# One product of 35 rows per output chunk for mean and shift, with zeroed rows at partitions 3 to 31, in a decoder layer on one core

### Which function is being tuned?

```
ada = c @ w_ada + b_ada;  sh1, sc1, g1, sh2, sc2, g2 = split(ada)
u   = x * (1 + sc1) + sh1
proj = u @ w_in ... pool branch, conv branch, gates ... @ w_o
x   = layernorm(ALPHA * x + g1 * mixed, ln1_g, ln1_b)
u2  = x * (1 + sc2) + sh2
h   = square(relu(u2 @ w_ff1 + b_ff1))           # 2048 -> 8192
x   = layernorm(ALPHA * x + g2 * (h @ w_ff2 + b_ff2), ln2_g, ln2_b)
```

### Which lines change?

The diff without the renamings that follow from it:

```diff
+ROWS = 35
@@ tables and statistics @@
-        row_f = [ada_raw[0:3, i, :] for i in range(AR)]
-        row_r = [overlay(f"row_r{i}", [P, US], F32R, at_ada + i * US * 4)[0:3, :] for i in range(AR)]
-        table_d, stat_d, stat_nd, stat_nl = (mask[0:3, i:i + 1] for i in range(4))
+        row_f = ada_raw[0:ROWS, 0, :]
+        row_r = overlay("row_r", [P, US], F32R, at_ada)[0:ROWS, :]
+        table_one, table_d, stat_d, stat_l = (mask[:, i:i + 1] for i in range(4))
+        g_part, b_part = slice(0, 3), slice(32, 35)
+        stat_r = overlay("stat_r", [P, PROMPT], F32R, at_c)[0:ROWS, :]
@@ SP @@
             for j in range(1, 4):
                 load_ff1(0, 1, j)
-            sp.wait_ge(ada_used, gap_used(GAP_ADA - 1))
+            sp.wait_ge(stat_zero, 1)
             for i, name in enumerate(("ln2_g", "ln2_b")):
-                for r in range(3):
-                    sp.dma_start(ada_raw[r:r + 1, i, :], a[name]).then_inc(rows_landed, 16)
+                for r in range(32 * i, 32 * i + 3):
+                    sp.dma_start(ada_raw[r:r + 1, 0, :], a[name]).then_inc(rows_landed, 16)
@@ POOL, behind res_ready @@
+            pool.wait_ge(mask_ready, 1)
+            pool.wait_ge(adat_ready, G_ALL)
+            nc.gpsimd.memset(ada_raw[:, 0, :], 0.0)
+            nc.gpsimd.memset(stat_r.bitcast(F32), 0.0)
+            pool.drain().then_inc(stat_zero, 1)
+            pool.wait_ge(rows_landed, 6 * 16)
+            for c in range(4):
...
+            r.then_inc(rows_ready, 1)
+
             pool.wait_ge(part_done, done(U_FF + 3 * 32 + 15))
             nc.gpsimd.memset(sum_x, 0.0).then_inc(sum_zeroed, 1)
-
-            for i in range(AR):
-                for c in range(4):
...
-            r.then_inc(rows_ready, 1)
@@ DVE, start of the program @@
-            (6 operations on mask, 2 drains)
+            (11 operations on mask, 6 drains)
@@ PE, last stage @@
-            def less_mean(k):
-            def add_shift(k):
+            def finish_y(k):
                 t, c = y_part[k]
-                mm(y_bank[k], std_r[:, t * P:(t + 1) * P], row_r[1][:, c * UC:(c + 1) * UC],
+                mm(y_bank[k], stat_r[:, t * P:(t + 1) * P], row_r[:, c * UC:(c + 1) * UC],
                    start=False, stop=True).then_inc(y_psum, 1)
...
-            pe.wait_ge(rows_ready, 1)
-            pe.wait_ge(off_rows, 1)
-            for k in range(3):
-                less_mean(k)
             pe.wait_ge(ln_std, 2)
             for t in range(2):
                 r = mm(ps_ada[:, t:t + 1], rstd[0:1, t * P:(t + 1) * P], ident[0:1, 0:1], start=True, stop=True)
             r.then_inc(col_psum, 1)
-            pe.wait_ge(std_rows, 1)
-            for k in range(3):
-                add_shift(k)
-            for k in range(3, 7):
-                less_mean(k)
-                add_shift(k)
+            pe.wait_ge(rows_ready, 1)
+            pe.wait_ge(stat_rows, 1)
+            for k in range(4):
+                finish_y(k)
             pe.wait_ge(col_ready, 1)
             put_y(7)
-            less_mean(7)
-            add_shift(7)
+            for k in range(4, 8):
+                finish_y(k)
```

More of the change, by code:

```diff
@@ L158, in build_layer @@
         ada = sb("ada", [P, 6 * NT, SEQS])
+        at_c = here()
         c_t = sb("c_t", [P, NT, C_AT + 32])
@@ L191, in build_layer @@
         alpha_b = G[:, NT + 10, NT * (SEQS + 1):NT * (SEQS + 1) + NT]
-        row_f = [ada_raw[0:3, i, :] for i in range(AR)]
-        row_r = [overlay(f"row_r{i}", [P, US], F32R, at_ada + i * US * 4)[0:3, :] for i in range(AR)]
-        row_hi = overlay("row_hi", [P, UC], F32R, at_row)[0:3, :]
-        table_d, stat_d, stat_nd, stat_nl = (mask[0:3, i:i + 1] for i in range(4))
-        off_hi, off_r, std_hi, std_r = (Gr[0:3, NT + i, 0:PROMPT] for i in (4, 6, 11, 15))
-        off_t, std_t = G[0:3, NT + 5, 0:PROMPT], G[0:3, NT + 13, 0:PROMPT]
+        row_f = ada_raw[0:ROWS, 0, :]
+        row_r = overlay("row_r", [P, US], F32R, at_ada)[0:ROWS, :]
+        row_hi = overlay("row_hi", [P, UC], F32R, at_row)[0:ROWS, :]
+        table_one, table_d, stat_d, stat_l = (mask[:, i:i + 1] for i in range(4))
+        g_part, b_part = slice(0, 3), slice(32, 35)
+        stat_r = overlay("stat_r", [P, PROMPT], F32R, at_c)[0:ROWS, :]
+        stat_hi, stat_t = Gr[:, NT + 4, 0:PROMPT], G[:, NT + 5, 0:PROMPT]
         y_rows = G[:, NT + 7, 0:NS * NT]
@@ L255, in build_layer @@
         mask_ready, rows_landed, rows_ready = sem("mask_ready"), sem("rows_landed"), sem("rows_ready")
-        off_ready, off_parts, off_rows, std_part, std_rows = (
-            sem("off_ready"), sem("off_parts"), sem("off_rows"), sem("std_part"), sem("std_rows"))
+        off_ready, off_parts, std_part, stat_zero, stat_rows = (
+            sem("off_ready"), sem("off_parts"), sem("std_part"), sem("stat_zero"), sem("stat_rows"))
         col_psum, col_ready, std_inv = sem("col_psum"), sem("col_ready"), sem("std_inv")
@@ L578, in _ @@
             pool.drain().then_inc(res_ready, 1)
+            pool.wait_ge(mask_ready, 1)
[5 more added lines that the diff above has]
+            for c in range(4):
+                cols = slice(c * UC, (c + 1) * UC)
+                g_cp(row_hi, row_f[:, cols])
+                g_ts(row_f[:, cols], row_f[:, cols], table_one[0:ROWS], None, ALU.mult)
+                pool.drain()
+                g_ts(row_hi, row_hi.bitcast(F32), table_d[0:ROWS], None, ALU.mult)
+                pool.drain()
+                r = g_tt(row_r[:, cols], row_f[:, cols], row_hi.bitcast(F32), ALU.add)
+                pool.drain()
+            r.then_inc(rows_ready, 1)
             pool.wait_ge(part_done, done(U_FF + 3 * 32 + 15))
             nc.gpsimd.memset(sum_x, 0.0).then_inc(sum_zeroed, 1)
[L583 to L586, removed]
-            for i in range(AR):
-                for c in range(4):
[L589 to L596, removed]
-            r.then_inc(rows_ready, 1)
             g_s = G[:, 0:NT, PROMPT:TOK]
@@ L770, in std @@
                     act.wait_ge(mask_ready, 1)
-                    nc.scalar.copy(off_hi, off[0:3, 0:PROMPT])
-                    nc.scalar.activation(off_t, off[0:3, 0:PROMPT], ACT.Identity, scale=stat_nl).then_inc(off_parts, 1)
+                    nc.scalar.copy(stat_hi[g_part], off[g_part, 0:PROMPT])
+                    nc.scalar.activation(stat_t[g_part], off[g_part, 0:PROMPT], ACT.Identity,
+                                         scale=stat_l[g_part]).then_inc(off_parts, 1)
                 act.drain()
@@ L838, in _ @@
             act.drain()
-            nc.scalar.activation(std_t, rstd[0:3, 0:PROMPT], ACT.Identity,
-                                 scale=cst[0:3, C_ID + 2:C_ID + 3]).then_inc(std_part, 1)
+            nc.scalar.activation(stat_t[b_part], rstd[b_part, 0:PROMPT], ACT.Identity,
+                                 scale=stat_l[b_part]).then_inc(std_part, 1)
             act.wait_ge(col_ready, 1)
@@ L905, in _ @@
             cp(c_t[:, :, C_AT:C_AT + SEQS], ps_adat[:, 0:NT * SEQS].rearrange("p (t s) -> p t s", t=NT)).then_inc(c_t_ready, 1)
-            unit_row = [cst[:, C_ID + i:C_ID + i + 1] for i in range(3)]
-            tt(mask[:, 0:1], unit_row[0], unit_row[2], ALU.add)
-            tt(mask[:, 1:2], unit_row[0], unit_row[1], ALU.add)
-            dve.drain()
-            tt(mask[:, 0:1], mask[:, 0:1], unit_row[1], ALU.subtract)
-            tt(mask[:, 1:2], mask[:, 1:2], unit_row[2], ALU.subtract)
-            ts(mask[:, 3:4], unit_row[2], -1.0, None, ALU.mult)
+            unit_row = {i: cst[:, C_ID + i:C_ID + i + 1] for i in (0, 1, 2, 32, 33, 34)}
+            tt(table_one, unit_row[1], unit_row[33], ALU.add)
+            tt(table_d, unit_row[0], unit_row[2], ALU.add)
+            tt(stat_d, unit_row[32], unit_row[33], ALU.add)
+            tt(stat_l, unit_row[34], unit_row[2], ALU.subtract)
+            dve.drain()
+            tt(table_d, table_d, unit_row[32], ALU.add)
+            for i in (34, 0, 1):
+                tt(stat_d, stat_d, unit_row[i], ALU.subtract)
+                dve.drain()
+            tt(table_d, table_d, unit_row[34], ALU.add)
+            tt(stat_d, stat_d, unit_row[2], ALU.add)
             dve.drain()
-            ts(mask[:, 2:3], mask[:, 1:2], -1.0, None, ALU.mult).then_inc(mask_ready, 1)
+            tt(table_d, table_d, table_one, ALU.subtract)
+            dve.drain().then_inc(mask_ready, 1)
             dve.wait_ge(vec_psum, 1)
@@ L1326, in _ @@
             norm(1)
+            dve.wait_ge(stat_zero, 1)
             dve.wait_ge(off_parts, 1)
-            stt(off_r, off_hi.bitcast(F32), stat_nd, off_t, ALU.mult, ALU.add).then_inc(off_rows, 1)
+            stt(stat_r[g_part], stat_hi[g_part].bitcast(F32), stat_d[g_part], stat_t[g_part], ALU.mult, ALU.add)
             dve.wait_ge(ln_std, 2)
-            cp(std_hi, rstd[0:3, 0:PROMPT])
+            cp(stat_hi[b_part], rstd[b_part, 0:PROMPT])
             nc.vector.reciprocal(std_rec, rstd[:, PROMPT:TOK]).then_inc(std_inv, 1)
@@ L1333, in _ @@
```

(3 more changed lines are left out.)

2 lines of the change are left out of this document (removed).

### What did one profiled run look like?

The page is one execution under the profiler, slowest core; times in us unless marked ns, Lnnn a source line. Parts: engine busy times, 40 slices in busy tenths (PEclk is TensorE's granted clock), DMA queues, the critical chain, the costliest instruction groups (busy, mean ns, idle before and its releaser), DMA issues.

```text
span 1486.6 us, 28280 instructions
## 1 busy us (share of the span) xinstructions
PE 1460.2 (98%) x11894; PEld 1373.4 (92%) x11894; DVE 859.9 (58%) x1033; ACT 530.4 (36%) x374; POOL 129.1 (9%) x99
## 2 busy tenths in 40 slices
PE   7999999999999999999899999999999999999998
PEld 5888888888988889899699999999999999999997
DVE  2777566565689565547754454554545545455557
ACT  2333223224224323324643433434334333343335
POOL 0000000000280000000040000000000000000970
PEclk9999999999999999999999999999999999999999
DMA  9985888888884986795955555555555555555541
GB/s 317 334 300 208 304 289 312 308 289 306 315 294 169 374 300 244 276 339 170 341 170 170 188 179 178 189 170 183 184 173 187 176 176 191 171 184 183 172 168 59
DMA packets 173854, 343.37 MB, mean 231 GB/s; under 512 B 5890, under 2 KB 15634, under 8 KB 173763
## 3 DMA queue, kind: packets, MB, share of 16 engines
q1 hardware_dynamic: 173022, 341.19, 66.2%
q0 software_dynamic: 368, 1.18, 0.3%
q10 hardware_dynamic: 404, 0.14, 0.0%
HBM read 340.19 MB, written 2.79 MB: 231 GB/s over the span
## 4 chain that ended last, share of the span: by engine, by line
PE 94%; DVE 3%; SPq 1%; DMA 1%; issue 1%; DVEq 0%; ACT 0%; ACTq 0%
PE main L1351 29%; PE main L1352 29%; PE main L1353 29%; PE ps_ada L1382 5%; SPq L349 1%; DMA raw<-in_w_in 1%; DVE w_lo L860 1%; PE ps_adat L1446 1%; DVE PB L1005 0%; DVE G L1220 0%; DVE U L1252 0%; DVE G L1214 0%; DVE PB L1010 0%; DVE G L985 0%; DVEq L1219 0%
## 5 line engine op out<-in xcount | busy, mean ns | idle before, releaser
L860 DVE TENSOR_TENSOR w_lo<-raw,w_hi 128x2048 fp32r<-128x2048 f32 (+1 forms) x213 | 489.8, 2299 | 468.3 <-ACT w_hi L618 467.7
L618 ACT ACTIVATE w_hi<-raw 128x2048 fp32r<-128x2048 f32 (+1 forms) x227 | 429.8, 1893 | 898.3 <-PE main L1353 898.3
L1351 PE MATMUL main<-U,w_hi 128*128 128x264 f32 (+1 forms) x2320 | 662.8, 286 | 10.7 <-issue 3.8
L1353 PE MATMUL main<-U,w_lo 128*128 128x264 f32 (+1 forms) x2320 | 659.2, 284 | 0.0
L1352 PE MATMUL main<-U,w_hi 128*128 128x264 f32 (+1 forms) x2192 | 620.8, 283 | 0.0
L1351 PEld LDWEIGHTS main<-U,w_hi 128*128 128x128 f32 x2320 | 436.7, 188 | 45.2 <-issue 34.5
L1353 PEld LDWEIGHTS main<-U,w_lo 128*128 128x128 f32 x2320 | 436.1, 188 | 0.0
L1352 PEld LDWEIGHTS main<-U,w_hi 128*128 128x128 f32 x2192 | 412.7, 188 | 0.0
L1351 PE MATMUL main<-H,w_hi 128*128 128x264 f32 x1280 | 365.0, 285 | 0.0
L1353 PE MATMUL main<-H,w_lo 128*128 128x264 f32 x1280 | 362.2, 283 | 0.0
L1352 PE MATMUL main<-H,w_hi 128*128 128x264 f32 x1152 | 327.3, 284 | 0.0
(11 more groups left out here) (234 smaller groups left out, 630.6 us busy)
## 6 DMA issues: line engine op xcount, KB each, us to landing
raw<-in_w_ff SPq DMA_DIRECT2D x128, 1024.0 KB, 5.2
ada_raw<-in_w_ada SPq DMA_DIRECT2D x80, 1024.0 KB, 7.0
raw<-in_w_in SPq DMA_DIRECT2D x63, 1024.0 KB, 9.4
raw<-in_w_o SPq DMA_DIRECT2D x16, 1024.0 KB, 9.3
raw<-in_w_pool_up SPq DMA_DIRECT2D x8, 1024.0 KB, 9.7
raw<-in_w_conv_up SPq DMA_DIRECT2D x8, 1024.0 KB, 10.8
PB<-in_w_ada SPq DMA_DIRECT2D x7, 1024.0 KB, 12.8
PB<-in_w_ada SPq DMA_DIRECT2D x8, 512.0 KB, 9.5
```

The costliest lines, as they stand in the source:

```text
L618: nc.scalar.activation(w_hi[:, s % HL, 0:size], raw[:, s, 0:size], ACT.Copy).then_inc(hi_ready, 1)
L860: tt(w_lo[:, s % HL, 0:size], raw[:, s, 0:size], w_hi[:, s % HL, 0:size].bitcast(F32), ALU.subtract).then_inc(unit_split, 1)
L1351: mm(out, wh, x_hi, start=start, stop=False)
L1353: return mm(out, wl, x_hi, start=False, stop=stop)
```

### How fast was the old version?

| what | value |
|---|---|
| median of 3 runs | 1486.63 us (1486.34 to 1489.24) |
| the profiled execution | 1488.49 us |
| its span in the profile | 1486.6 us, 28280 instructions |
| PE busy | 1460.2 us, 98% |
| DVE / ACT / POOL busy | 859.9 / 530.4 / 129.1 us |
| mean granted TensorE clock | 0.996 |
| DMA | 343.37 MB, mean 231 GB/s |

### What happened to the run time?

Slower: a run takes 1.0% more time than it did.

The changed kernel takes 1503.29 us (median of 5 runs, 1501.80 to 1504.81), the kernel before 1488.41 in the same session (5 runs, 1486.34 to 1489.24). The ratio is 1.0102, its 95% interval 1.009 to 1.0113: slower by 14.9 us. The forecast was 1502.3, as +15.7 over a median of 1486.63.

What follows compares the result with a forecast made beforehand. PE's matmul stream was taken to bound the kernel: hole 14.7, low clock 1.8 and end -0.8 gave +15.7 us on the median of 1486.63, so 1502.3 us. The range was 1499.5 to 1507.5.

Steps and rivals of the forecast that it cites:

- What bounds it: Whole kernel: PE's hardly interrupted matmul stream, busy 1460.2 of 1486.6 us; an edit counts only at the ends or by interrupting it.
- POOL relieved: POOL's residual scaling: without DVE's split of F8 beside it, a tile gains 2.06 us and L577 about 2.07.
- SP, landing, ACT, DVE: F8's path after stat_zero: six rows 1.91 us, landing 5.2, ACT 1.92, DVE's split 2.29, first eviction 0.49.
- The hole: PE ahead of F8, first quarter: idle from 771.2 to 785.9, costing 14.7 us, one hole only.
- The clock: PE just behind the hole: a stretch at half clock costs 1.8 us, bounds 0 and 3.6.
- The end: Last stage: three products fewer ahead of the first store bring it and the end 0.8 us sooner.
- What costs nothing: Masks at the start, POOL's table work moved to about 778 to 810, ACT's and DVE's end operations: no cost.
- The hidden wait: Rival, SP's wait: stat_zero by 759.4 leaves only the end's gain, 1485.8 us; chance 0.04.
- Full clock after the hole: Rival, PE behind the hole: clock stays full, 1.8 us less, 1500.5 us; chance 0.15.
- POOL at its old pace: Rival, residual scaling: POOL not relieved of DVE's splits, 4.1 us more, 1506.4; chance 0.12, shared with the slow burst.
- the long product of 35 rows: Rival, last stage: one takes as long as the two products it replaces, the end gains nothing, 1503.1 us; chance 0.03.
- The slow burst: Rival, F8's load: it shares with the three loads behind it, adding 2.2 us or more; chance 0.12, shared with POOL's pace.

Runs made afterwards that it cites:

- the wait alone: The kernel before, with only POOL's memset of ada_raw behind the residual and SP's wait for it ahead of the six table rows added: 1505.6 us, ratio 1.0114.
- the two runs with more products: Changed kernel with POOL's memsets moved early, plus four extra 35-row products, behind the first four chunks or ahead of chunk 0: 1486.08 us behind, 1487.57 ahead.
- early zeroing: The changed kernel with POOL's two memsets and their waits moved ahead of its wait for the last modulation vectors: 1486.01 us, ratio 0.9985.
- four memsets: The changed kernel with four memsets of the table buffer in place of one, each with a drain: 1509.79 us, ratio 1.015.
- 37 products: The changed kernel with 37 products of constants into an unused bank, put on PE between F7's and F8's blocks: 1502.78 us, ratio 1.0094.
- more mask operations: The kernel before with five more one-column operations and four drains on DVE between its masks: 1488.13 us, ratio 0.9998.
- more ahead: The changed kernel with POOL's memsets moved early and four more 35-row products, all ahead of that for chunk 0: 1487.57 us, one run.
- 30: The changed kernel with 30 products of constants into an unused bank, put on PE between F7's and F8's blocks: 1504.42 us, ratio 1.0108.

### Why was the prediction right, point by point?

The mechanism was right: SP's wait, the hole that it makes, the low clock behind it and the first store at the end. The closeness of the sum is in part luck: the hole was put 1.0 us too small, the clock 0.4 too large, and a gain of 0.4 stood in no step.

- **What bounds it.** Right: a stream of matmuls that an edit must interrupt to matter. The wait moved behind the loads left 1486.57, the wait alone cost 17.
- **POOL relieved.** Predicted: tiles and L577 shorter by 4.13 us. Measured: 12.71 - 10.63 and 2.48 - 0.43, together 4.13. From the first tile (759.9 before) `stat_zero` was to come after 14.0 us; SP's first row starts 771.60 - 757.66 = 13.94 after it. The memset was 1.80 where 1.79 was worked out from two smaller ones, and 0.30 for 0.32.
- **SP, landing, ACT, DVE.** 2.07 us from the first row to F8's issue (1.95 predicted), 5.44 for the landing (5.2), 1.92 for ACT (1.92), 2.67 for DVE (2.29), 0.4 for the eviction (0.49). DVE's split is 0.38 longer, with POOL's table work beside it (L592, 1.56 us from 780.92): the prediction had it among the bounds, up to 1.1, and not in the sum.
- **The hole.** 14.7 predicted, 15.65 measured in the same way, from the start that was possible to the one that came. Of the 1.0, some 0.6 are those of the point above, 5.44 and 2.67 above all; the prediction's own terms add up to 785.8, where it wrote 785.9. The other 0.4 is the misread row: PE was ready for F8 at 770.85, not at 771.22, so the prediction's own end of the hole gives 15.05. That PE runs dry 10.9 us after POOL's first tile is the same in both kernels (770.85 - 759.95, 768.55 - 757.66). One hole only, as forecast.
- **The clock.** 1.8 predicted. The low stretch under work was some 3.5 us, and it cost 1.35 to 1.45. Choosing the start's row over that of the 2 us hole at 724 was right in this case.
- **The end.** -0.8 predicted, -0.7 measured between the two profiles, and for the reason given, the first store; the two runs with more products show it. The first store came 0.6 sooner, not 0.8: the three products of 0.90 are gone, but the two columns of std, now in front, take 0.53 in the chain where they took 0.34. A product of 35 rows costs what one of 3 did. That work behind the first store doesn't count holds for the changed kernel; for the old end two profiles contradict it.
- **What costs nothing.** The masks cost nothing, but they were not neutral: about 0.4 us of gain in and behind the first layernorm came with them, which no step had.
- **The sum.** Between the first moment products of the two layernorms (L1586 before, L1599 after) it is 1469.14 - 703.05 = 766.09 us before and 1483.85 - 701.10 = 782.75 now, +16.7 where 16.5 was predicted for hole and clock; hole and clock gave 15.65 + 1.35 = 17.0, less the 0.4 of the last point. With the 0.7 at the end +16.0, against a forecast of +15.7. The two medians of the session differ by 14.9, a us less. The profiled executions differ by 14.0, because the changed kernel's ran 1.9 us earlier at its start: DVE's first product `U<-Uf,U` lies at 28.62, and at 30.52 before. That position was 28.6 to 30.7 over all profiles, also between kernels with the same start, so one execution each can't say whether the changed kernel starts earlier. This stays open. The early zeroing gains 2.5 us by its median; the end gives 0.7 to 1.2 of them and DVE's lost gap 0.4, and the rest stays open too.
- **The rivals.** The hidden wait wants `stat_zero` by 759.4, and the early zeroing brings it at about 748: that rival's 1485.8 is what it does, 1486.01. Full clock after the hole, 1500.5, is ruled out by the windows; POOL at its old pace, 1506.4, by 10.63 and 0.43; the long product of 35 rows by 0.23 to 0.29. The slow burst did not come in the change (5.44), but it came with the wait alone, where the same first load took 7.23, 2 us more than the 5.2. So the order of a ring did not put the 2.2 out, as the prediction had it, and why the landing varies stays open.

### What carries over to other kernels?

An engine that issues DMAs in a fixed order holds back all that is queued behind a wait, however small what the wait is for: here 48 KB of table rows needed late held back 4 MB of weights needed soon. Before a wait is put into such a queue, ask when its producer can signal, what stands in front of that producer's work, and what load stands behind; then move the work ahead of the producer's own wait, or the wait behind the urgent loads. Both cures kept the gain of the edit. Where the stores fill the end of a program, first ask what the edit gives to the first store; then whether the last ones are ready in time.

### What did the runs show that was not expected?

- The clock fell at different times after PE's last matmul: some 2 us in the changed kernel, 4.6 us with the wait alone (776.2 after 771.5) and with four memsets (773.7 after 769.0). It stayed low for 3.3 to 5.0 us under work. A hole of 3 us behind busy products was followed by a fall once. The price of the low clock was 1.3 to 2.3 us.
- The clock also fell in the first layernorm, at about 714, in four of the eleven profiles (early zeroing, 37 products, more mask operations, more ahead), and not in the kernel before. With more mask operations PE had gaps of 1.55 and 0.97 us there, none longer:

```profile
714.00:716.00 2.00, 1.81 (x8) 1.84 (x9) 1.85 (x6) 1.51 (x4) 0.00 (x0) 0.56 1.04 384
```

  So gaps as short as that at 724, which left the clock at 1.00 in the kernel before, were followed by the low clock in other executions. These low stretches cost nothing: PE's wait for DVE behind them, 1.7 to 1.8 us elsewhere, shrank to 0.3 or less.
- The first load of the burst landed after 5.44, 7.23, 5.23, 5.74 and 6.64 us in the five profiles with the hole (change, wait alone, four memsets, 30 and 37 products), with the same four or five loads behind it; the prediction took 5.2 from single loads before, and its one burst had 5.1.
- The 0.46 us of idle time on DVE in the first layernorm came and went with five instructions at the start of its program.
